# A hybrid DeltaNet, window attention and PEER block on eight cores: order of the work on the second half of h and of the key and value projection

### What does this kernel compute?

```python
# x (1, 1024, 1024); mod = silu(c) @ ada_w + ada_b; shift1, scale1, ... = split(mod, 6)
h = rms_norm(x, norm1_gain) * (1.0 + scale1) + shift1
dn_qkv, dn_a, dn_b, dn_z, sw_q, sw_k, sw_v, g_dn, g_sw = split_columns(h @ w_in, IN_SIZES)
dn_qkv = silu(causal_depthwise_conv(dn_qkv, conv_w))      # 4 taps along the sequence
dq, dk, dv = split_columns(dn_qkv, (512, 512, 512))       # 4 heads of 128 each
dq, dk = l2_normalize(dq), l2_normalize(dk)               # per head
log_decay = -exp(dn_a_log) * softplus(dn_a + dn_dt_bias)  # dn_a, dn_b: the "logits", 4 + 4 columns
beta = sigmoid(dn_b)
o_dn = gated_delta_rule_chunked(dq, dk, dv, log_decay, beta)
...
```

### Which lines change?

x of the first half is loaded in two pieces of four blocks, and x of the second half after all adaT and weight loads. VectorE adds the squares of two blocks before TensorE sums them over the partitions. In the first half VectorE multiplies x by the root, and ScalarE applies scale and shift, in pieces of 128 tokens (`shifts` holds the shift, zeroed for tiles that aren't valid). The squares of the second half are taken after the first half's h. In the second half VectorE makes one block of h whole and then the low part of the block before; TensorE takes each block as it comes, with the logits and three key blocks. The logits take two matmuls with high and low weights side by side, added up later by the matmul that transposes them (`add_parts`). ScalarE computes the last tap of every convolution, and VectorE adds the other three; all keys are convolved before the values' blocks.

```diff
-CONV_ORDER = [(0, 0), (0, 1), (0, 2), (0, 3), (0, 4), (1, 0), (0, 5), (1, 1), (0, 6), (1, 2), (0, 7), (1, 3), (1, 4), (1, 5), (1, 6), (1, 7)]
+CONV_ORDER = [(0, 0), (0, 1), (0, 2), (0, 3), (1, 0), (1, 1), (1, 2), (1, 3), (0, 4), (0, 5), (0, 6), (0, 7), (1, 4), (1, 5), (1, 6), (1, 7)]
...
+shifts = at("shifts", [P, DC, TILES], 5.75)
...
 wab = at("wab", [P, DC, 2 * H], 10.6875)
-wabhi = at("wabhi", [P, DC, 2 * H], 10.9375, F32R)
-wablo = at("wablo", [P, DC, 2 * H], 11.1875, F32R)
+wabs = at("wabs", [P, DC, 2, 2 * H], 10.9375, F32R)
+wabhi, wablo = wabs[:, :, 0], wabs[:, :, 1]
+add_parts = wab[0:4 * H, 0]
...
     sp.dma_start(vrow[0:1], a["c_valid"]).then_inc(first_in, 16)
     xT = a["xT"].rearrange("(k p) t -> p k t", p=P)
-    def window(half):
+    def window(half, ks, landed):
         hs = slice(half * HALF, (half + 1) * HALF)
-        sp.dma_start(XH[:, :, hs], xT[:, :, hs]).then_inc(x_in[half], 16)
+        sp.dma_start(XH[:, ks, hs], xT[:, ks, hs]).then_inc(landed, 16)
...
         sp.dma_start(ada1[:, k % ADA_SLOTS], ada_pairs[:, k, 0:2]).then_inc(ada1_in[k % 5], 16)
-    window(0)
+    window(0, slice(0, 4), first_x_in)
+    window(0, slice(4, DC), x_in[0])
     sp.dma_start(cols[:], a["p_cols"]).then_inc(const_in, 16)
     sp.dma_start(wab[:], a["w_ab"]).then_inc(const_in, 16)
...
-    window(1)
     ada_early(5)
     ada_early(6)
     kv_weights(3)
     ada_early(7)
+    window(1, slice(0, DC), x_in[1])
     sp.dma_start(masks[:, 0:3 * P], a["c_masks"][:, 0:3 * P]).then_inc(masks_in, 16)
     sp.dma_start(wmask[:], a["c_wmask"]).then_inc(masks_in, 16)
...
 def _(pe):
-    def square_sums(half, k):
-
-        pe.wait_ge(sq_ready, half * DC + k + 1)
-        pe.matmul(ps[:, 6 + half, :], ones, sq[:, k % SQ_RING], start=(k == 0), stop=(k == DC - 1)).then_inc(sq_sum, 1)
+    def paired_sums(half, pairs):
+
+        for i in pairs:
+            pe.wait_ge(sq_paired, half * DC // 2 + i + 1)
+            pe.matmul(ps[:, 6 + half, :], ones, sq[:, 2 * i % SQ_RING], start=(i == 0), stop=(i == DC // 2 - 1)).then_inc(sq_sum, 2)
...
-        return exact3(ps[0:2 * H, bank, :], wabhi[:, k], wablo[:, k], hhi[:, k], hlo[:, k], k == 0, k == DC - 1)
+        both = wabs[:, k].rearrange("p a n -> p (a n)")
+        pe.matmul(ps[0:4 * H, bank, :], both, hhi[:, k], start=(k == 0), stop=False)
+        return pe.matmul(ps[0:4 * H, bank, :], both, hlo[:, k], start=False, stop=(k == DC - 1))
     def logits_to_tokens(half, bank):
...
+            mm = pe.matmul(ps[:, bank, 2 * H * t:2 * H * (t + 1)], abT[:, c0:c0 + P], add_parts, start=True, stop=True)
         mm.then_inc(ab_tr, 1)
...
         mm.then_inc(rows_mm, 1)
-    for k in range(DC):
-        square_sums(0, k)
+    paired_sums(0, range(DC // 2))
     for k in range(DC):
         pe.wait_ge(w_lo, k + 1)
         pe.wait_ge(h_lo, k + 1)
         for m in range(KV - 1):
+            if (k, m) == (DC - 1, 3):
+                paired_sums(1, range(0, 2))
             mm = kv_block(m, k, m)
             if k == DC - 1:
                 mm.then_inc(kv_mm, 1)
-        if k in (4, 5):
-            for j in range(4):
-                square_sums(1, 4 * (k - 4) + j)
+    pe.wait_ge(wab_lo, 2)
+    pe.wait_ge(kv_copied, 1)
+    for k in range(DC):
+        decay_logits(k, 0)
+        if k in (1, 4):
+            paired_sums(1, range(2 + k // 4, 3 + k // 4))
     pe.wait_ge(rstd_ready, 2)
-    pe.wait_ge(wab_lo, 1)
-    for i in range(DC + 2):
-        if i < DC:
-            mm = kv_block(KV - 1, i, KV - 1)
-            if i == DC - 1:
-                mm.then_inc(kv_mm, 1)
-        if i == 2:
-            pe.wait_ge(kv_copied, 1)
-        if i >= 2:
-            decay_logits(i - 2, 0).then_inc(h_free, 1)
...
-    pe.wait_ge(kv_copied, 2)
+    pe.wait_ge(kv_copied, 5)
     for k in range(DC):
         pe.wait_ge(h_lo, DC + k + 1)
         mm = decay_logits(k, 1)
-    mm.then_inc(ab_mm, 1)
+        if k == DC - 1:
+            mm.then_inc(ab_mm, 1)
+        for m in range(3):
+            mm = kv_block(m, k, m + 2)
+            if k == DC - 1:
+                mm.then_inc(kv_mm, 1)
     logits_to_tokens(0, 0)
-    for m in range(KV):
+    logits_to_tokens(1, 1)
+    for m in range(3, KV):
         bank = (m + 2) % 8
         if bank == 0:
...
         mm.then_inc(kv_mm, 1)
-        if m == 0:
-            logits_to_tokens(1, 1)
-        elif m == 3:
+        if m == 4:
             pe.wait_ge(ab_copied, 1)
             pe.wait_ge(gate_dve, 4)
             pe.wait_ge(masks_in, 32)
             mul(ps[:, 0, 0:COLS], tri, ld)
             mul(ps[:, 0, COLS:2 * COLS], ones, ld).then_inc(g_mm, 1)
-        elif m == 4:
-            pe.wait_ge(kv_silu, KV)
+            pe.wait_ge(kv_silu, H)
             key_rows(range(0, 3))
         elif m == 5:
+            pe.wait_ge(kv_silu, 2 * H)
             key_rows(range(3, 6))
...
     def h_high(half, k):
-        act.wait_ge(h_ready, half * DC + k + 1)
         if half:
-            act.wait_ge(h_free, k + 1)
+            act.wait_ge(h_ready, DC + k + 1)
+            act.wait_ge(h_free, k + 1) if k < DC - 1 else act.wait_ge(kv_mm, KV)
         act.activation(hhi[:, k], XH[:, k, half * HALF:(half + 1) * HALF], ACT.Copy).then_inc(h_hi, 1)
     def kv_out(half, m):
         act.wait_ge(kv_mm, half * KV + m + 1)
         bank = (m + 2 * half) % 8
         c0 = TAPS - 1 + half * HALF
+        if half or m < H:
+            last_tap(half, m, ps[:, bank, :])
         act.activation(pre[:, m, c0:c0 + HALF], ps[:, bank, :], ACT.Copy).then_inc(kv_copied, 1)
+    def last_tap(half, m, x):
+
+        tap = TAPS * (H + m) + TAPS - 1
+        return act.activation(kv[:, m, half * HALF:(half + 1) * HALF], x, ACT.Identity, scale=CONV[:, tap:tap + 1])
+
     def logits_out(half):
-        act.wait_ge(ab_mm, 1) if half else act.wait_ge(h_free, DC)
-        act.activation(abT[:, half * HALF:(half + 1) * HALF], ps[0:2 * H, half, :], ACT.Copy).then_inc(abT_ready, 1)
+        act.wait_ge(ab_mm, 1) if half else act.wait_ge(h_free, 1)
+        act.activation(abT[:, half * HALF:(half + 1) * HALF], ps[0:4 * H, half, :], ACT.Copy).then_inc(abT_ready, 1)
     def kv_act(half, m):
...
     for k in range(DC):
         square(0, k)
     act.wait_ge(const_in, 32)
-    act.activation(wabhi[:], wab[:], ACT.Copy).then_inc(w_hi, 1)
+    act.activation(wabhi, wab[:], ACT.Copy).then_inc(w_hi, 1)
     inverse_root(0)
+    def h_shift(half, k):
+
+        for t in range(4 * half, 4 * half + 4):
+            x = XH[:, k, t * P:(t + 1) * P]
+            e = act.activation(x, x, ACT.Identity, scale=amp1[:, k:k + 1], bias=shifts[:, k, t:t + 1])
+        me.mark(e)
+        me.wait()
+    weight_high(0)
     for k in range(DC):
-        weight_high(k)
+        act.wait_ge(h_ready, k + 1)
+        h_shift(0, k)
         h_high(0, k)
-        if k in (4, 5):
-            for j in range(4):
-                square(1, 4 * (k - 4) + j)
+        if k < DC - 1:
+            weight_high(k + 1)
+    for k in range(4):
+        square(1, k)
+    act.wait_ge(zeros, 1)
+    kv_out(0, 0)
+    for k in range(4, DC):
+        square(1, k)
+    kv_out(0, 1)
     inverse_root(1)
-    act.wait_ge(zeros, 1)
-    for m in range(KV - 1):
-        kv_out(0, m)
+    kv_out(0, 2)
+    kv_out(0, 3)
     for k in range(DC):
         h_high(1, k)
-        if k == 5:
+        if k < 3:
+            kv_out(0, 4 + k)
+        elif k == 3:
+            logits_out(0)
+        elif k == 4:
             kv_out(0, KV - 1)
-    logits_out(0)
+
+    def first_half_tap(m):
+        last_tap(0, m, pre[:, m, TAPS - 1:TAPS - 1 + HALF]).then_inc(tapped, 1)
+    act.wait_ge(h_ready, 2 * DC)
+    act.wait_ge(kv_copied, KV)
+    for m in range(H, KV - 1):
+        first_half_tap(m)
     logits_out(1)
-    kv_out(1, 0)
+    for m in range(3):
+        kv_out(1, m)
     act.wait_ge(gate_dve, 1)
     z2f, lnsf = z2.rearrange("p a n -> p (a n)"), lns.rearrange("p a n -> p (a n)")
...
-    kv_act(1, 0)
-    kv_act(1, 1)
-    kv_out(1, 3)
-    kv_act(1, 2)
+    for m in range(3):
+        kv_act(1, m)
+    kv_out(1, 4)
     kv_act(1, 3)
-    kv_out(1, 4)
     def key_rows(tiles):
...
-    def modulation(k):
-
+    def first_dot(k):
         dve.wait_ge(ada1_in[k % 5], 16 * (1 + k // 5))
         ada_block(k, ada1[:, k % ADA_SLOTS, 0])
+
+    def modulation(k):
+
         ada_block(DC + k, ada1[:, k % ADA_SLOTS, 1])
         dve.wait_ge(ada_dot, 2 * k + 2)
         if k == 0:
             dve.wait_ge(const_in, 32)
         me.mark(dve.tensor_tensor(mod[:, k:2 * DC:DC], modc[:, k:2 * DC:DC], ADAB[:, k:2 * DC:DC], ALU.add))
         me.wait()
-        dve.scalar_tensor_tensor(amp1[:, k:k + 1], mod[:, DC + k:DC + k + 1], 1.0, G1[:, k:k + 1], ALU.add, ALU.mult).then_inc(mod_ready, 1)
-        dve.wait_ge(mod_ready, k + 1)
+        dve.tensor_scalar(shifts[:, k], vrow[:, 0:T:P], mod[:, k:k + 1], None, ALU.mult)
+        me.mark(dve.scalar_tensor_tensor(amp1[:, k:k + 1], mod[:, DC + k:DC + k + 1], 1.0, G1[:, k:k + 1], ALU.add, ALU.mult))
```

(116 more changed lines are left out.)

### What does the profiler show before the change?

One profiled execution on the slowest core, in us unless ns is written; L12 is line 12 of the kernel. 1 busy time (PEld: TensorE's weight loads), 2 busy tenths in 40 slices (PEclk: granted clock), 3 DMA queues, 4 the chain that ended last, 5 costly groups with the idle time before them and its releaser, 6 DMA issues.

```text
span 817.1 us, 9713 instructions; the slowest of 8 cores (798.6 to 817.1 us)
## 1 busy us (share of the span) xinstructions
PE 759.3 (93%) x3499; PEld 559.8 (69%) x3499; DVE 666.3 (82%) x1053; ACT 457.9 (56%) x750; POOL 40.2 (5%) x35
## 2 busy tenths in 40 slices
PE   6799999999989899799999999999999999998995
PEld 2567587894489854676665776667888876666664
DVE  1799798688857663669999979999999988888886
ACT  3344336451465411943556855448788776777674
POOL 0000000402303200000000000000000000000000
PEclk9899999999989999799999999999999999999998
DMA  8980436959535869938999786557999999999992
GB/s 259 310 281 1 122 99 209 319 154 280 145 107 155 289 210 339 343 131 277 341 357 338 255 288 206 195 184 234 333 326 330 330 310 329 332 324 318 326 335 118
DMA packets 64996, 207.12 MB, mean 253 GB/s; under 512 B 14258, under 2 KB 35506, under 8 KB 47412
## 3 DMA queue, kind: packets, MB, share of 16 engines
q1 hardware_dynamic: 64948, 206.49, 77.1%
HBM read 204.38 MB, written 2.10 MB: 253 GB/s over the span
## 4 chain that ended last, share of the span: by engine, by line
PE 45%; DVE 27%; DMA 22%; ACT 3%; issue 2%; SPq 1%; DVEq 0%; ACTq 0%
DMA raw<-in_v 16%; PE ps L669 9%; PE ps L670 9%; PE ps L671 9%; PE ps L723 7%; DVE hot L2012 4%; DVE low_part L1895 4%; PE ps L1093 4%; DMA wq<-in_w_q 4%; DVE kv L1593 3%; DVE hot L2018 2%; PE ps L665 2%; PE ps L1108 2%; DVE solve L1753 1%; DVE masks L1751 1%
## 5 line engine op out<-in xcount | busy, mean ns | idle before, releaser
L1895 DVE TENSOR_TENSOR low_part<-raw,high_part 128x1024 fp32r<-128x1024 f32 x218 | 257.7, 1220 | 32.1 <-ACT high_part L1452 30.5
L1452 ACT ACTIVATE high_part<-raw 128x1024 fp32r<-128x1024 f32 x218 | 221.9, 1058 | 57.3 <-DMA raw<-in_v 47.0
L669 PE MATMUL ps<-high_part,wthl 128*128 128x512 f32 x256 | 104.2, 407 | 10.4 <-DVE low_part L1895 9.2
L670 PE MATMUL ps<-low_part,wthl 128*128 128x512 f32 x256 | 100.2, 392 | 0.0
L671 PE MATMUL ps<-high_part,wthl 128*128 128x512 f32 x256 | 100.1, 391 | 0.0
L669 PE MATMUL ps<-high_part,h2hi 128*128 128x512 f32 x180 | 79.3, 441 | 3.5 <-DVE low_part L1895 3.4
L669 PEld LDWEIGHTS ps<-high_part,wthl 128*128 128x128 f32 x256 | 48.0, 187 | 35.9 <-issue 15.1
L1093 PE MATMUL ps<-raw,h2T 128*128 128x512 f32 x152 | 71.4, 592 | 0.0
L671 PE MATMUL ps<-high_part,h2lo 128*128 128x512 f32 x180 | 70.7, 393 | 0.0
L670 PE MATMUL ps<-low_part,h2hi 128*128 128x512 f32 x180 | 70.4, 391 | 0.0
L1459 ACT ACTIVATE actg<-ps 128x512 f32<-128x512 f32 x32 | 35.7, 1114 | 49.9 <-PE ps L1093 41.0
(11 more groups left out here) (325 smaller groups left out, 1285.9 us busy)
## 6 DMA issues: line engine op xcount, KB each, us to landing
raw<-in_u SPq DMA_DIRECT2D x64, 1024.0 KB, 7.7
raw<-in_v SPq DMA_DIRECT2D x64, 1024.0 KB, 26.3
XH<-in_adaT SPq DMA_DIRECT2D x32, 512.0 KB, 7.7
ada<-in_adaT SPq DMA_DIRECT2D x8, 1024.0 KB, 16.9
wg<-in_w_own SPq DMA_DIRECT2D x4, 2048.0 KB, 17.6
wq<-in_w_q SPq DMA_DIRECT2D x2, 4096.0 KB, 32.5
XH<-in_xT SPq DMA_DIRECT2D x2, 2048.0 KB, 17.1
wraw<-in_w_kv SPq DMA_DIRECT2D x4, 1024.0 KB, 16.7
```

Source lines behind the costliest of these rows:

```text
L669: pe.matmul(o, wh, xh, start=start, stop=False)
L670: pe.matmul(o, wh, xl, start=False, stop=False)
L1452: act.activation(high_of(n).rearrange("p a n -> p (a n)"), raw_of(n).rearrange("p a n -> p (a n)"), ACT.Copy).then_inc(part_high, 1)
L1895: dve.tensor_tensor(low_of(i), raw_of(i), high_of(i).bitcast(F32), ALU.subtract).then_inc(low_dve, 1)
```

### How long did it take before?

| | |
|---|---|
| time, median of 3 (lowest, highest) | 819.68 us (818.07, 840.24) |
| the profiled execution: its own time, its span | 818.87 us, 817.1 us |
| spans of the eight cores | 798.6 to 817.1 us |
| TensorE busy | 759.3 us (93%) |
| VectorE busy | 666.3 us (82%) |
| ScalarE busy | 457.9 us (56%) |
| DMA, mean over the span | 253 GB/s, 207.12 MB |
| chain that ended last | PE 45%, DVE 27%, DMA 22%, ACT 3% |

### What was predicted before the run?

TensorE was taken to set the time until the solve stage. Of 11.4 us saved there, a 1.5 us wait for the root and VectorE's late second half left 8 us; likeliest 811.5 us, range 804 to 819.

### What happened to the run time?

Change in run time: -0.51%.

The changed kernel takes 814.83 us (median of 7; 813.19 to 842.19) beside 819.68 us; the ratio is 0.9949, 95% interval 0.9926 to 0.9973, or some 4 us. Some executions of either kernel run with a lower granted clock on one die and take up to 842 us; ratios leave them out. The time lies inside the predicted range, on the side that was forecast, with about half of the 8.2 us that were forecast.

What follows compares the result with a forecast made beforehand.

Steps and rivals of the forecast that it cites:

- TensorE bounds the stage: Until the solve stage begins, TensorE sets the time, busy without a gap from 52.3 to 89.9 us.
- 11.4 us less work and wait: TensorE ahead of the solve: squares 3.4 us, logits 4.0 us, earlier start 2 us, shorter waits on VectorE perhaps 2 us.
- new wait for the root of the second half: Second half: x comes last, its squares follow the first half, and TensorE waits some 1.5 us for the root.
- the start: First half starts earlier, with eight square records fewer and x landing sooner; 2 us of some 5 counted, DMA being full.
- TensorE's waits for the low part of h: VectorE's 6.0 us step per block loses a 0.76 us pass to ScalarE, so TensorE waits perhaps 2 us less.
- VectorE's half of the forecast: Second-half h about 7 us later on VectorE; key exponents only some 4 us earlier, solve start at 147 us, 8 us won.
- 8.5 us of taps: Convolutions: VectorE gets back 16 x 0.53 = 8.5 us of taps.
- What is won there is won at the end: At the stage's end, neg_split at 154.9 us: the gain there, 8 us, carries to the end, since everything behind hangs on it.
- The strongest way to the other side: Late second half of h makes logits, convolutions and key rows wait in turn; about 823 us, still within 2%.

### Why was the prediction right, and where it was not?

**The cause of the gain.** The changed kernel is 0.5% faster (ratio 0.9949, 0.9926 to 0.9973), because the load of the 128 diagonal blocks, which starts the triangular solve, is issued 4.8 us earlier (182.0 to 177.2 us, mean of the cores), and the load of the solve's results 5.1 us earlier (214.8 to 209.8 us). The load of the blocks waits for 32 small stores, and these stand behind 11.5 MB of weights and adaT in SyncE's one DMA queue. The first of those loads needs a buffer that VectorE frees when it has used two adaT pieces placed late among its convolutions, and VectorE is there 4.4 us earlier (131.4 to 127.0 us). Two parts are needed for that: the shorter convolutions on VectorE and TensorE's shorter work, which they would otherwise wait for. With the taps back on VectorE and all else of the change kept, the kernel took 1.004 times the time of before (1.0009 to 1.0071). With the last tap alone moved to ScalarE in the kernel before, it took 822.6 and 823.9 us beside 824.0 us: VectorE then waited 3.50 instead of 1.12 us for a result of TensorE ahead of those pieces.

**TensorE bounds the stage: right.** From 62.5 us to the solve stage it is busy all but 0.2 us of 82. The prediction counted 11.4 us less work and wait, and 1.5 us of new wait for the root of the second half, together 9.9 us; the first matmul of the next part, the attention's keys, starts at 135.6 instead of 146.4 us, 10.8 us earlier. The sum comes close because its errors nearly cancel: the start was undersized (the first product 3.1 us earlier, at 25.2 instead of 28.3 us, not 2), TensorE's waits for the low part of h did not shrink by the 2 us counted (6.8 us before, 6.9 us after), and the wait of 1.5 us for the root of the second half did not come (TensorE is idle for 0.2 us from 62.5 to 80.3 us).

**VectorE's half of the forecast: wrong.** The prediction said that h of the second half starts 7 us later, so that VectorE's late stage eats half of the 8.5 us of taps and the solve stage begins 8 us earlier. In fact h of the second half starts 4.4 us later (70.4 to 74.8 us), and this cost almost nothing: in the kernel before, VectorE had finished the products at 82 us and then took one low part at a time, since ScalarE could round a block only when TensorE had freed its buffer. The last low part ended at 91.2 us before and ends at 91.5 us now. So the late second half ate nothing of the taps: the exponents of the keys come 9.3 us earlier (146.0 to 136.7 us) instead of 4, and neg_split, the first step of the solve stage, 11.0 us earlier (153.8 to 142.8 us, mean of the cores) instead of 8. With all taps back on VectorE and the rest kept, neg_split came at 148.3 us, so the taps are worth 5.4 us of the 11.0 there and the rest 5.6 us; moved alone, in the kernel before, they were worth 0.9 us, as VectorE then waited for TensorE. Rows of the kernel before that show the pace at which VectorE was fed (start, us, what, idle before):

```profile
83.36 0.69 DVE L1567 TENSOR_TENSOR hlo<-XH,hhi 128x512 fp32r<-128x512 f32 x1 [0.64 <-ACT hhi L1177]
84.73 0.69 DVE L1567 TENSOR_TENSOR hlo<-XH,hhi 128x512 fp32r<-128x512 f32 x1 [0.68 <-ACT hhi L1177]
```

**"What is won there is won at the end": wrong, and this is the larger error.** Of the 11.0 us only 4.8 are left at the load of the blocks. In the changed kernel the DMA engines are full with weights until 167 us, the block stores stand behind them in the same queue, 18 of the 32 are still to be issued then, and each costs SyncE a median of 0.43 us. With VectorE's late adaT products put four and three convolutions earlier, and nothing else changed, that stretch began 8.8 us sooner, the load of the blocks came 7.0 us sooner, and the ratio to before fell to 0.9872 (0.9821 to 0.9924). With 4 MB of gate weights put behind the stores the load of the blocks came 7.3 us sooner, but the ratio was 0.9933 (0.9884 to 0.9982), since the solve's results then took 9.2 us from their store to their load, behind the same weights, instead of 3.6 us. The same edit in the kernel before brought the load of the blocks only 1.6 us, from 182.0 to 180.4 us: there the last block product ended at 176.2 us, so that the stores could not have been through much sooner. With these weights out of the way the change is worth 10.5 us at that load (180.4 to 169.9 us), so the queue is what swallowed the difference.

The two errors have opposite signs: 8 us forecast at the solve, 11 measured there, 4.8 passed on. The time of 814.8 us lies in the forecast range of 804 to 819 us, but as far as the size of the gain goes that is in part luck and in part the width of the range. The reason given for a gain smaller than TensorE's, VectorE's late second half, was not the real one.

**The strongest way to the other side** was that the late second half makes logits, convolutions and key rows wait in turn. It didn't happen: VectorE is idle for 2.1 us at the logits (1.39 and 0.70), and for 0.4 us ahead of the value blocks.

Left open: how the gain at the load of the blocks spreads to the end core by core. The spans of the cores in one profile differ by 8 to 18.5 us, more than the effect, so the end is compared by ratios of whole runs alone.

### What carries over to other kernels?

When a stage gets faster, ask what the next stage waits for besides its engines: here small stores on the critical path stood in one queue behind 11.5 MB of weights, and the queue's start hung on a side job of VectorE. Place the side job that frees a transfer by what the transfer blocks, not by where the engine has room; moving it four and three convolutions forward gave about as much again as the whole change (ratio 0.9872 instead of 0.9949). Moving big loads behind the small ones only shifts the wait, if the next small ones meet them.

### What did the runs show of the hardware?

With large transfers under way, issuing itself slows down: in the changed kernel the 32 stores of 16 KB took SyncE a median of 0.43 us each and up to 3.45 us, and four pieces of adaT took it 7.68 us. With the DMA engines idle, at 127.35 us, two such pieces took 1.21 us.

```profile
L521 SPq DMA_DIRECT2D scratch_blocks<-L_all x32: 414/433/3449, 149.2 to 176.1; - x32
```

VectorE's three multiply-adds of a convolution take 2.32 us at 134.06 us, with GpSimd idle, and 4.36 us at 137.1 us, while GpSimd builds its diagonal matrices (changed kernel). In the kernel before they take 2.33 us and, beside GpSimd at 148.6 us, 4.30 us. No run takes GpSimd's work away, so the cause is not shown by itself. In the changed kernel, by engine (start, us, what):

```profile
137.11 4.36 DVE L1666 SCALAR_TENSOR_TENSOR kv<-pre,cols,kv 128x512 f32<-128x512 f32 x3 [0.20 <-ACT pre L1192]
...
136.99 9.47 POOL L637 TENSOR_TENSOR L_all<-keep,small 128x512 f32<-128x512 f32 x8 [136.55 <-DVE small L1703]
```
